# A tenth expert-weight buffer on the residual rows' place, parts round ten buffers, and half of the register loads moved into the expert loop

## The chip, the cores and the metric

The kernel runs on one core of one Trainium2 chip. The metric is the device time of one execution in microseconds (us). The kernel before took 1118.8 us, the median of three runs (1118.19 to 1122.3).

## The reference

One layer of a streaming encoder is computed for 512 prompt tokens and 8 x 16 sample tokens, 640 tokens of width 1024 in all. Sparse attention and stick-breaking attention are merged, projected and added to the input: `x = x + g1 * mix`. These are the residual rows. Then comes the part in which the change lies, a mixture of 16 experts:

```
h = rms_norm(x, norm2_g) * (1 + sc2) + sh2
for e in range(16):
    hidden = silu(h @ w_gate[e]) * (h @ w_up[e])      # 1024 -> 512
    y = y + gates[:, e:e+1] * (hidden @ w_down[e])    # 512 -> 1024
x = x + g2 * y
```

`gates` is zero but for two experts of each token. Each expert has three weight matrices of 1024 x 512 floats (2 MB each, 6 MB an expert, 96 MB in all). Everything is f32.

## The kernel before

**Staging of the expert phase.** Each expert's weights come as three parts of 2 MB: part `w` = 0 and 1 hold halves of gate and up, part 2 holds down. Part `w` of expert `e` has the number 3e + w, 0 to 47. Nine buffers (`mw`) hold them. Expert `e` uses buffers 3(e % 3), +1 and +2, each with a semaphore `w_ld`. The buffers lie where earlier stages have finished: old weight slabs, the transposed features, the gate weights, and at the end of the scratch area.

**Units.** The token-expert pairs are laid out in units of 32 rows. Each expert has at least two units, and how many it has is known only at run time. The index of each expert's first unit stands in `unit_0`. TensorE reads it into registers by `value_load`, and a loop runs over the expert's units with these registers as its bounds. In each unit TensorE does the gate and up products (line 2143, 64 matmuls), turns the next unit's rows (line 2136, two transposes), does the down product of the unit before (line 2155, 32 matmuls), and turns the hidden rows (line 2149). GpSimd gathers each unit's rows from `h2_rows` (line 797) and a scale (line 800), and adds each unit's result onto `out_y` with an indirect DMA (line 839). The residual rows `x1` have been stored in `out_y` beforehand (line 786, five DMAs, semaphore `x1_st`).

**What sets the order of the weights.** SyncE issues all 48 parts in order (line 677). Parts 0 to 3 go when the merge of the branches is done with its weights. Parts 4 to 6 go when the output projection is done, and part 7 after the router's logits. Part 8 goes into the scratch area's end when `slots_ready`, the stores of `h2_rows`, the first gather `hx_ld[0]` and `unit_w_ready` have come. From part 9 on each part waits until its buffer was read: `gate_up_used` (counted by ScalarE at the end of an expert's units) for parts 0 and 1, and `down_used` (counted by VectorE at the first unit of the next expert) for part 2.

**Before the loop.** VectorE works out the units' places. When `unit_0` is there (`firsts_ready`, line 1532) TensorE loads 15 of its entries (line 2113). Then it waits for `entries_ready` (line 1549) and multiplies the tables that say which row goes in which slot (line 2118). From its result come `slots_ready`, and GpSimd's first gather. A second product (line 2125) gives the weights of the slots, `unit_w_ready` (line 1591), and ScalarE copies the first unit's rows (line 1110). At the head of the last expert TensorE makes one more load, from `unit_n` (line 2183).

Of the kernel before, what the change touches and what calls it, by code (L numbers as in the profile page):

```python
# [35 lines left out]
KD = D // P  # L36
SEQ = 512
DEC_B, DEC_S, PAST = 8, 16, 512
NT = SEQ // P + DEC_B * DEC_S // P
# [7 lines left out]
NE, NG, EPG = 16, 4, 4  # L47
# [16 lines left out]
UNITS = 2 * NE + 36  # L64
# [8 lines left out]
SLAB = 4096  # L73
NSLAB = 4
O_F = NSLAB * SLAB
O_QB = O_F + 5120
# [5 lines left out]
O_H = O_OB + 2560  # L82
# [6 lines left out]
O_TMP = O_ST + 180  # L89
N_TMP = 9830  # L90
# [55 lines left out]
def build(nc, a, o, scratch):  # L146

    ctx = ExitStack()
    with ctx:
        def sem(name):  # L150
            return ctx.enter_context(nc.semaphore(name))
# [4 lines left out]
        def view(at, n, pat=None, **dims):  # L156
            v = mem[:, at:at + n]
            return v if pat is None else v.rearrange(pat, **dims)
# [13 lines left out]
        slab_no = {s: n for n, s in enumerate(slabs)}  # L172
# [128 lines left out]
        for n, name in enumerate("p q r s m1 u v m2".split()):  # L301
# [29 lines left out]
        unit_n, unit_0, pairs = view(tb + 6, NE).bitcast(I32), view(tb + 22, NE).bitcast(I32), view(tb + 38, 1).bitcast(I32)  # L331
# [8 lines left out]
        assert rt + 330 + NE * (MOST - 2) <= O_TMP + 7168  # L340

        mw_at = [SLAB * (slab_no[("bra",)] % NSLAB), SLAB * (slab_no[("brb",)] % NSLAB), O_QB, O_QB + SLAB,
                 SLAB * (slab_no[("wo", 0)] % NSLAB), SLAB * (slab_no[("wo", 1)] % NSLAB), O_F, O_QB + 2 * SLAB, O_TMP + N_TMP - SLAB]
        assert O_QB + 3 * SLAB <= 33792 and rt + 330 <= O_TMP + N_TMP - SLAB
        mw = [view(i, SLAB) for i in mw_at]
        hx = [view(O_TMP + QUART * j, QUART) for j in range(2)]
# [28 lines left out]
        def by_k(w, c, n, k=KD):  # L375
            return w[:, c:c + n].rearrange("(k p) n -> p k n", k=k)

        def slab_moves(s, n):

            f, k8, k4 = slab[n % NSLAB], slab_k[n % NSLAB], slab_4[n % NSLAB]  # L380
            if s[0] == "ada":
                return [(k8, a["w_ada"][s[1]])]
            if s[0] == "in":
                w = 68 if s[1] == "kiwi" else 512
                return [(k8[:, :, 0:w], a[f"w_in_{s[1]}"])]
            if s[0] == "gl":
                return [(k8, by_k(w_in, D * s[1] + 512 * s[2], 512))]
            if s[0] == "bra":
                w = a["w_branch_a"][0].rearrange("(g r d) n -> g d r n", g=AKV, r=REP)
                return [(k4[HD * g:HD * g + HD], w[g]) for g in range(AKV)]  # L390
            if s[0] == "brb":
                return [(k4, by_k(a["w_branch_b"][0], 0, D, 4))]
            if s[0] == "wo":
                return [(k8, by_k(a["w_out"][0], 512 * s[1], 512))]
            if s[0] == "idx":
                return [(f[:, 0:2048], a["cache_idx_kT"])]
            if s[0] == "av":
                v = f.rearrange("p (b c n) -> p b c n", b=DEC_B, c=4)
                src = a["cache_a_v"][0].rearrange("b (c p) h d -> b p c (h d)", p=P)
                return [(v[:, b], src[b]) for b in range(DEC_B)]  # L400
            return b_moves(s[1], f[:, 0:2048], f[:, 2048:4096])

        def b_moves(b, keysT, vals):
            return [(keysT, a["cache_b_kT"][b]),
                    (vals.rearrange("p (c n) -> p c n", c=4), a["cache_b_v"][0, b].rearrange("(c p) h d -> p c (h d)", p=P))]
# [175 lines left out]
        mod_st, x1_st, idx_ready, cond_ready = sem("mod_st"), sem("x1_st"), sem("idx_ready"), sem("cond_ready")  # L581
# [2 lines left out]
        weights_ready, at_pos_ready, unit_w_ready = (sem(n) for n in "weights_ready at_pos_ready unit_w_ready".split())  # L584
        xb_ld = sem("xb_ld")
        gx_ld = [sem(f"gate_half_loaded{g}") for g in range(2)]
        w_ld = [sem(f"expert_part_loaded{i}") for i in range(9)]
        gate_up_used, down_used = sem("gate_up_used"), sem("down_used")
        wr_ld, tables_zero = sem("wr_ld"), sem("tables_zero")
        hx_ld, g2_ld, y_st = ([sem(f"{n}{j}") for j in range(2)] for n in ("rows_loaded", "scale_loaded", "rows_added"))  # L590
# [54 lines left out]
        @block.sync  # L645
        def _(sp):
            sp.dma_start(view(O_CF, NCF), a["const_f"]).then_inc(c_ld, 16)
            for t in range(NT):
                sp.dma_start(xt[:, t, :], xs if t == SMP else xp[P * t:P * t + P, :]).then_inc(tile_ld[t], 16)
            for n, s in enumerate(slabs):  # L650
                if n >= NSLAB:
                    sp.wait_ge(slab_used, n - NSLAB + 1)
                for dst, src in slab_moves(s, n):
                    sp.dma_start(dst, src).then_inc(slab_ld[n % NSLAB], 16)
                if s == ("b", 2):

                    sp.wait_ge(bv_done, NU)
                    sp.dma_start(kaT.rearrange("p b s -> p (b s)"), a["cache_a_kT"]).then_inc(ka_ld, 16)
                if s == ("b", XB - 1):

                    sp.wait_ge(av_done, NA)
                    for dst, src in b_moves(XB, xb[0], xb[1]):
                        sp.dma_start(dst, src).then_inc(xb_ld, 16)
                if n == NSLAB + 1:
                    sp.dma_start(view(O_CB, NCB // 2), a["const_b"]).then_inc(cb_ld, 16)
                if s == ("brb",):

                    sp.wait_ge(bv_done, NB)
                    sp.wait_ge(rows_st, 160)
                    for g in range(2):  # L670
                        sp.dma_start(gx[g], by_k(w_in, D * g + 512, 512)).then_inc(gx_ld[g], 16)

            def expert_part(e, w):

                k = 3 * (e % 3) + w
                src = a["w_exp_down"][0, ORDER[e]] if w == 2 else a["w_exp_gu"][ORDER[e], w]
                sp.dma_start(mw[k].rearrange("p (k n) -> p k n", k=4 if w == 2 else KD),
                             src.rearrange("(k p) n -> p k n", p=P)).then_inc(w_ld[k], 16)

            sp.wait_ge(merge_read, 1)
            for w in range(3):
                expert_part(0, w)
            expert_part(1, 0)
            sp.wait_ge(wo_done, 1)
            expert_part(1, 1)
            expert_part(1, 2)
            expert_part(2, 0)
            sp.wait_ge(e_in, 1)
            expert_part(2, 1)  # L690
            sp.wait_ge(slots_ready, 1)
            sp.wait_ge(h2_st[0], 48)
            sp.wait_ge(h2_st[1], 32)
            sp.wait_ge(hx_ld[0], 16)
            sp.wait_ge(unit_w_ready, 1)
            expert_part(2, 2)
            for e in range(3, NE):
                for w, part_used in enumerate((gate_up_used, gate_up_used, down_used)):
                    sp.wait_ge(part_used, e - 2)
                    expert_part(e, w)  # L700

            def hold(sm, val):
                sp.wait_ge(sm, val)
                sp.sem_inc(held["sp"], 1)

            n = nc.sync.value_load(pairs[0:1, 0:1], min_val=1, max_val=PAIRS)
            for j in range(2):
                hold(y_st[j], n * 16 + 16)
                hold(hx_ld[j], n * 16 + 48 - 16 * j)
                hold(g2_ld[j], n * 16 + 16)  # L710
# [925 lines left out]
        def _(pe):  # L1636
            mm, tr = nc.tensor.matmul, nc.tensor.transpose

            def slab_wait(s):
                n = slab_no[s]  # L1640
                pe.wait_ge(slab_ld[n % NSLAB], landed[n])
                return n % NSLAB
# [108 lines left out]
            n = slab_wait(("in", "qb"))  # L1751
# [14 lines left out]
            n = slab_wait(("idx",))  # L1766
# [336 lines left out]
            for t in range(NT - 1):  # L2103
                k = NT - 1 - t
# [4 lines left out]
            for t in range(NT):  # L2109
                last = mm(b[:, 0:NE], ones_b, sel_b[:, t, :], start=(t == 0), stop=(t == NT - 1))  # L2110
            filled("cnt", last)
            pe.wait_ge(firsts_ready, 1)
            firsts = [0] + [nc.tensor.value_load(unit_0[0:1, e:e + 1], min_val=2 * e, max_val=UNITS - 2 * (NE - e))
                            for e in range(1, NE)]
            pe.wait_ge(entries_ready, 1)
            b = may_fill("slots")
            for c in range(2 * NT):
# [40 lines left out]
                last.then_inc(down_full, 1)  # L2158

            def parts(e):  # L2160
                return [mw[3 * (e % 3) + w].rearrange("p (k n) -> p k n", k=4 if w == 2 else KD) for w in range(3)]

            def last_down(u, e):
                pe.wait_ge(w_ld[3 * (e % 3) + 2], 16 * (e // 3 + 1))
                hold(hidT_done, u)
                hold(yj_ready, u + 1)
                down(parts(e)[2])
# [11 lines left out]
            pe.wait_ge(hx_ready, 1)  # L2179
            turn_x()  # L2180
            for e in range(NE):
                if e == NE - 1:
                    n = nc.tensor.value_load(unit_n[0:1, e:e + 1], min_val=2, max_val=MOST + 1)
                    firsts.append(firsts[e] + n)
                for w in range(2):
                    pe.wait_ge(w_ld[3 * (e % 3) + w], 16 * (e // 3 + 1))
                unit(firsts[e], e, e - 1 if e else None)
                with pe.Fori(firsts[e] + 1, firsts[e + 1]) as u:
                    unit(u, e, e)
            last_down(firsts[NE], NE - 1)  # L2190

# [55 lines left out]
```

## Time and profile before

| | |
|---|---|
| median of three runs | 1118.8 us |
| the profiled execution, its own time | 1114.54 us |
| its span, first to last instruction | 1112.7 us |
| TensorE busy (PE) | 1001.7 us, 90% |
| TensorE weight loads busy (PEld, beside PE) | 603.9 us, 54% |
| VectorE, GpSimd, ScalarE busy | 380.9, 254.8, 229.1 us |
| DMA | 215.5 MB, mean 194 GB/s over the span |
| line 2143, gate and up products | 178.7 us, 3072 matmuls = 48 units of 64 |
| line 2155, down products | 92.8 us, 1536 matmuls |

Times in the views count from the span's start. The expert loop runs from 793 us to 1101 us. A row of the timeline gives start, duration, engine, line and operation, and in brackets how long the engine was idle before and what ended it.
### The profile page before, as it was taken

How to read it: one execution, taken by the hardware profiler on the slowest of the kernel's cores; microseconds unless marked ns; L12 is line 12 of the kernel's file. 1: busy time of each engine (PE TensorE's matmuls, PEld its weight loads, DVE VectorE, ACT ScalarE, POOL GpSimd, SP SyncE). 2: the span in 40 equal slices, each digit the busy share in tenths (PEclk: the TensorE clock that was granted, in tenths of full speed). 3: DMA queues.
4: the chain of work that ended last, by engine and by line, in shares of the span. 5: the costliest groups of instructions: out<-in, count | busy, mean ns of one | idle time of the engine just before them, and what ended most of it. 6: DMA issues, size and time to landing. Idle time of an engine off the chain costs nothing.

```text
span 1112.7 us, 23212 instructions
## 1 busy us (share of the span) xinstructions
PE 1001.7 (90%) x9004; PEld 603.9 (54%) x9009; DVE 380.9 (34%) x927; ACT 229.1 (21%) x478; POOL 254.8 (23%) x351
## 2 busy tenths in 40 slices
PE   5999999998988978899999998991699999998995
PEld 4445764455754655577677763441455555554552
DVE  4000838976757744200000002337222222121221
ACT  5011222016654424200000001111111011011110
POOL 1000110211000000030000001001266566565665
PEclk9999999999989999999999999995699999999998
DMA  9543544327020048870040009219399999999963
GB/s 383 219 161 118 212 177 195 118 85 259 1 76 1 2 151 303 250 233 10 1 151 1 0 1 351 86 42 394 127 358 375 376 375 374 379 371 378 373 214 62
DMA packets 80341, 215.50 MB, mean 194 GB/s; under 512 B 6525, under 2 KB 16813, under 8 KB 76546
## 3 DMA queue, kind: packets, MB, share of 16 engines
q1 hardware_dynamic: 63424, 179.12, 43.0%
q0 software_dynamic: 16816, 35.18, 11.2%
q8 instruction: 60, 0.98, 0.4%
q14 instruction: 23, 0.19, 0.1%
q10 hardware_dynamic: 18, 0.04, 0.0%
HBM read 198.85 MB, written 15.46 MB: 193 GB/s over the span
## 4 chain that ended last, share of the span: by engine, by line
PE 72%; DMA 12%; DVE 6%; ACT 4%; issue 4%; SPq 1%; POOL 0%; POOLq 0%; DVEq 0%; ACTq 0%
PE ps L2030 12%; PE ps L2143 11%; PE ps L1709 10%; DMA mem<-in_w_exp_gu 8%; PE ps L2041 6%; PE ps L2155 5%; PE ps L2085 4%; PE ps L1737 3%; PE ps L1756 3%; DMA mem<-in_w_in_qa 2%; PE ps L1832 2%; PE ps L1670 2%; DMA mem<-in_x_sample 1%; ACT mem L997 1%; PE ps L2136 1%
## 5 line engine op out<-in xcount | busy, mean ns | idle before, releaser
L2143 PE MATMUL ps<-mem 128*32 128x256 f32 x3072 | 178.7, 385 | 9.6 <-DMA mem<-in_w_exp_gu 8.5
L2030 PE MATMUL ps<-mem 128*128 128x320 f32 x512 | 139.2, 432 | 1.1 <-DVEq L1390 1.1
L2143 PEld LDWEIGHTS ps<-mem 128*32 128x32 f32 x3072 | 98.5, 111 | 73.2 <-issue 13.7
L2030 PEld LDWEIGHTS ps<-mem 128*128 128x128 f32 x512 | 97.2, 190 | 41.7 <-issue 1.3
L1709 PE MATMUL ps<-mem 128*128 128x512 f32 (+1 forms) x320 | 113.3, 514 | 1.8 <-ACT mem L957 0.9
L773 POOL TENSOR_TENSOR mem<-mem 128x320 f32<-128x320 f32 x16 | 13.8, 860 | 380.4 <-DVEq L1426 380.4
L2155 PE MATMUL ps<-mem 128*32 128x256 f32 x1536 | 92.8, 382 | 1.4 <-DVE mem L1602 1.4
L1709 PEld LDWEIGHTS ps<-mem 128*128 128x128 f32 x320 | 54.1, 190 | 58.6 <-issue 58.6
L839 POOL DMA_INDIRECT out_y<-mem x48 | 76.9, 1602 | 37.7 <-issue 22.9
L1423 DVE TENSOR_TENSOR mem<-mem,ps 128x320 f32<-128x320 f32 x32 | 15.6, 487 | 192.8 <-PE ps L2041 192.8
L2085 PE MATMUL ps<-mem 128*128 128x512 f32 x160 | 72.3, 608 | 2.1 <-POOL mem L773 2.1
L1614 DVE TENSOR_TENSOR mem<-mem,ps 128x128 f32<-128x128 f32 x48 | 13.8, 287 | 172.6 <-ACT mem L1124 169.4
L2041 PE MATMUL ps<-mem 128*128 128x320 f32 x256 | 70.3, 433 | 0.1
L797 POOL DMA_INDIRECT mem<-h_rows,mem x53 | 51.3, 968 | 75.0 <-DVEq L1573 26.4
L1124 ACT ACTIVATE mem<-ps 128x128 f32<-128x128 f32 x48 | 13.3, 277 | 247.4 <-PE ps L2143 247.4
L2155 PEld LDWEIGHTS ps<-mem 128*32 128x32 f32 x1536 | 45.0, 109 | 34.2 <-issue 9.5
L2041 PEld LDWEIGHTS ps<-mem 128*128 128x128 f32 x256 | 48.6, 190 | 20.7 <-issue 0.6
L800 POOL DMA_INDIRECT mem<-mod_rows,mem x50 | 49.2, 984 | 15.2 <-issue 13.1
L1067 ACT ACTIVATE mem<-ps 128x320 f32<-128x320 f32 x32 | 14.0, 437 | 185.8 <-PE ps L2030 185.8
L2085 PEld LDWEIGHTS ps<-mem 128*128 128x128 f32 x160 | 30.4, 194 | 38.7 <-issue 38.7
L1608 DVE SCALAR_TENSOR_TENSOR mem<-ps,mem 128x256 f32 x48 | 23.2, 484 | 72.6 <-PE ps L2155 68.9
L1248 DVE MAX8 mem<-mem 128x8 f32<-128x644 f32 (+3 forms) x65 | 41.0, 631 | 2.2 <-DVE mem L1252 0.2
(304 smaller groups left out, 1195.0 us busy)
## 6 DMA issues: line engine op xcount, KB each, us to landing
mem<-in_w_exp_gu SPq DMA_DIRECT2D x32, 2048.0 KB, 26.0
mem<-in_w_exp_down SPq DMA_DIRECT2D x16, 2048.0 KB, 23.9
mem<-in_w_ada SPq DMA_DIRECT2D x12, 2048.0 KB, 12.6
mem<-in_cache_b_kT SPq DMA_DIRECT2D x8, 1024.0 KB, 6.8
mem<-in_cache_b_v SPq DMA_DIRECT2D x8, 1024.0 KB, 9.7
mem<-in_w_in_gl SPq DMA_DIRECT2D x4, 2048.0 KB, 14.1
mem<-in_w_out SPq DMA_DIRECT2D x2, 2048.0 KB, 10.3
out<-mem POOLq DMA_DIRECT2D x10, 256.0 KB, 2.3
```

Source lines behind the costliest of these rows:

```text
L797: pool.indirect_dma_start(hx[j], None, h2_quarts, bass.IndirectOffsetOnAxis(ap=at, axis=0)).then_inc(hx_ld[j], 16)
L800: pool.indirect_dma_start(g2_rows[j], None, mod_quarts, bass.IndirectOffsetOnAxis(ap=at, axis=0)).then_inc(g2_ld[j], 16)
L839: pool.indirect_dma_start(y_quarts, bass.IndirectOffsetOnAxis(ap=idx_out[j][:, 1:2], axis=0), yj[j], None, compute_op=ALU.add).then_inc(y_ ...
L1248: step(v.max(top8, sc))
L1709: last = mm(b[:, 0:w], hT[:, k, P * t:P * t + P], slab_k[n][:, k, 0:w], start=(k == 0), stop=(k == KD - 1))
L1737: last = mm(b, hT[:, k, P * t:P * t + P], slab_k[n_qa][:, k, :], start=(k == 0), stop=(k == KD - 1))
L1756: last = mm(b[:, 0:320], slab_k[n][:, k, P * m:P * m + P], hT[:, k, 320 * h:320 * h + 320], start=(k == 0), stop=(k == KD - 1))
L2030: last = mm(b[:, 0:320], w[:, k, P * (m % 4):P * (m % 4) + P], hT[:, k, 320 * h:320 * h + 320], start=(k == 0), stop=(k == KD - 1))
L2041: last = mm(b[:, 0:320], slab_4[slab_no[s_] % NSLAB][:, k, P * m:P * m + P], rows_of[:, k, 320 * h:320 * h + 320], start=(k == 0), stop=(k ...
L2085: last = mm(b, mergedT[:, k, P * t:P * t + P], slab_k[sn][:, k, :], start=(k == 0), stop=(k == KD - 1))
L2143: last = mm(bank(1)[UNIT * h:UNIT * h + UNIT, 0:2 * P], x_, parts(e)[h // 2][:, k, 2 * P * (h % 2):2 * P * (h % 2 + 1)], start=(k == 0), s ...
L2155: last = mm(bank(7)[UNIT * n_:UNIT * n_ + UNIT, 0:QUART], hidT[:, UNIT * h:UNIT * h + UNIT], w[:, h, QUART * n_:QUART * n_ + QUART], start ...
```

## The change

The list of buffers gets a tenth place, at `O_H` (20 KB in each partition, of which 16 KB are used). There the residual rows `x1` lie until they are stored. It stands ninth in the list, and the end of the scratch area becomes the tenth. The parts go round all ten buffers in order: part 3e + w lies in buffer (3e + w) % 10. Part 8 now waits for `x1_st` (all five stores landed) and goes to the new buffer. Part 9 takes the place and the waits that part 8 had. From part 10 on part m waits for the use of part m - 10, where it was m - 9.

The register loads of `unit_0` are split. Eight (experts 1 to 8) stay where all 15 were. The other seven stand at the heads of experts 8 to 14 in the loop, each for the expert after it.

```diff
-                 ... O_F, O_QB + 2 * SLAB, O_TMP + N_TMP - SLAB]
+                 ... O_F, O_QB + 2 * SLAB, O_H, O_TMP + N_TMP - SLAB]
+        NMW = len(mw_at)
...
-        w_ld = [sem(f"expert_part_loaded{i}") for i in range(9)]
+        w_ld = [sem(f"expert_part_loaded{i}") for i in range(NMW)]
...
             def expert_part(e, w):
-                k = 3 * (e % 3) + w
+                k = (3 * e + w) % NMW
...
             expert_part(2, 1)
+            sp.wait_ge(x1_st, 16 * NT)
+            expert_part(2, 2)
             sp.wait_ge(slots_ready, 1)
             sp.wait_ge(h2_st[0], 48)
             sp.wait_ge(h2_st[1], 32)
             sp.wait_ge(hx_ld[0], 16)
             sp.wait_ge(unit_w_ready, 1)
-            expert_part(2, 2)
-            for e in range(3, NE):
-                for w, part_used in enumerate((gate_up_used, gate_up_used, down_used)):
-                    sp.wait_ge(part_used, e - 2)
-                    expert_part(e, w)
+            expert_part(3, 0)
+            for m in range(NMW, 3 * NE):
+                before = m - NMW
+                sp.wait_ge(down_used if before % 3 == 2 else gate_up_used, before // 3 + 1)
+                expert_part(m // 3, m % 3)
...
+            EARLY = 9
             firsts = [0] + [nc.tensor.value_load(unit_0[0:1, e:e + 1], min_val=2 * e, max_val=UNITS - 2 * (NE - e))
-                            for e in range(1, NE)]
+                            for e in range(1, EARLY)]
...
+            def part_wait(e, w):
+                pe.wait_ge(w_ld[(3 * e + w) % NMW], 16 * ((3 * e + w) // NMW + 1))
...
             for e in range(NE):
+                if EARLY <= e + 1 < NE:
+                    firsts.append(nc.tensor.value_load(unit_0[0:1, e + 1:e + 2], min_val=2 * e + 2,
+                                                       max_val=UNITS - 2 * (NE - e - 1)))
                 if e == NE - 1:
                     n = nc.tensor.value_load(unit_n[0:1, e:e + 1], min_val=2, max_val=MOST + 1)
                     firsts.append(firsts[e] + n)
                 for w in range(2):
-                    pe.wait_ge(w_ld[3 * (e % 3) + w], 16 * (e // 3 + 1))
+                    part_wait(e, w)
```

## Rows read from the trace of the kernel before

**Rows 1.** Page part 2, 40 slices: TensorE and DMA busy, in tenths

```profile
PE   5999999998988978899999998991699999998995
DMA  9543544327020048870040009219399999999963
```

**Rows 2.** Stretches: engines' busy us, granted clock, DMA share, GB/s

```profile
774.00:780.00 6.00, 0.00 (x0) 0.00 (x0) 4.68 (x12) 1.27 (x1) 0.00 (x0) 0.50 1.03 388
781.00:791.00 10.00, 6.26 (x30) 5.69 (x30) 4.21 (x17) 0.00 (x0) 2.03 (x2) 0.50 0.09 26
800.00:807.00 7.00, 5.92 (x99) 3.66 (x99) 0.94 (x3) 2.44 (x6) 1.13 (x2) 1.00 0.12 20
865.00:1060.00 195.00, 188.32 (x3048) 101.73 (x3044) 40.19 (x122) 21.38 (x62) 119.63 (x152) 0.99 1.06 375
```

**Rows 3.** Waits of TensorE, 793 to 1101: us in total, times, longest

```profile
PE ps L2143 <- DMA mem<-in_w_exp_gu: 8.5, 4, 3.2
```

**Rows 4.** Timeline of TensorE in the loop

```profile
864.69 3.66 PE L2143 MATMUL ps<-mem 128*32 128x256 f32 x64 [1.81 <-DMA mem<-in_w_exp_gu]
926.19 3.66 PE L2143 MATMUL ps<-mem 128*32 128x256 f32 x64 [0.60 <-DMA mem<-in_w_exp_gu]
947.39 5.04 PE L2143 MATMUL ps<-mem 128*32 128x256 f32 x64 [2.88 <-DMA mem<-in_w_exp_gu]
1006.77 3.66 PE L2143 MATMUL ps<-mem 128*32 128x256 f32 x64 [3.20 <-DMA mem<-in_w_exp_gu]
1073.66 3.66 PE L2143 MATMUL ps<-mem 128*32 128x256 f32 x64
1079.74 3.66 PE L2143 MATMUL ps<-mem 128*32 128x256 f32 x64
```

**Rows 5.** Timeline of SyncE's queue, weight parts

```profile
791.49 0.37 SPq L677 DMA_DIRECT2D mem<-in_w_exp_down  x1
805.88 0.99 SPq L677 DMA_DIRECT2D mem<-in_w_exp_gu  x2
977.59 11.80 SPq L677 DMA_DIRECT2D mem<-in_w_exp_gu  x2
```

**Rows 6.** Chain that ended last, 750 to 812 and 850 to 1113

```profile
776.29 1.41 DVE mem L1547
777.76 3.65 issue
781.41 1.87 PE ps L2118 x10
785.31 2.76 DMA mem<-h_rows,mem
792.12 6.70 DMA mem<-h_rows,mem
...
978.00 28.33 DMA mem<-in_w_exp_gu
```

**Rows 7.** Line 2113, then line 2183: ns min/median/max, first and last start

```profile
L2113 PEldq TENSOR_LOAD <-mem x15: 295/301/488, 771.4 to 780.7; - x15
L2183 PEldq TENSOR_LOAD <-mem x1: 297/297/297, 1078.7 to 1078.7; - x1
```

**Rows 8.** Line 786, the stores of the residual rows: starts, landing

```profile
L786 POOL DMA_DIRECT2D out_y<-mem x5: 532/534/534, 756.2 to 758.3; - x5
DMA to landing us min/median/max: 10.2/13.0/15.9
```

**Rows 9.** Timelines of VectorE and ScalarE ahead of the loop

```profile
778.94 0.17 DVE L1557 CAST mem<-mem 128x16 int32<-128x16 f32 x1
783.30 0.23 DVE L1563 COPY mem<-ps 128x68 f32<-128x68 f32 x1 [4.20 <-PE ps L2118]
791.17 0.23 DVE L1591 COPY mem<-ps 128x68 f32<-128x68 f32 x1 [2.98 <-PE ps L2125]
791.43 0.42 ACT L1110 ACTIVATE mem<-mem 128x256 f32<-128x256 f32 x1 [12.38 <-DVE mem L1591]
```

More of the change, by code:

```diff
@@ L342, in build @@
         mw_at = [SLAB * (slab_no[("bra",)] % NSLAB), SLAB * (slab_no[("brb",)] % NSLAB), O_QB, O_QB + SLAB,
-                 SLAB * (slab_no[("wo", 0)] % NSLAB), SLAB * (slab_no[("wo", 1)] % NSLAB), O_F, O_QB + 2 * SLAB, O_TMP + N_TMP - SLAB]
+                 SLAB * (slab_no[("wo", 0)] % NSLAB), SLAB * (slab_no[("wo", 1)] % NSLAB), O_F, O_QB + 2 * SLAB, O_H, O_TMP + N_TMP - SLAB]
+        NMW = len(mw_at)
         assert O_QB + 3 * SLAB <= 33792 and rt + 330 <= O_TMP + N_TMP - SLAB
@@ L2160, in parts @@
             def parts(e):
-                return [mw[3 * (e % 3) + w].rearrange("p (k n) -> p k n", k=4 if w == 2 else KD) for w in range(3)]
+                return [mw[(3 * e + w) % NMW].rearrange("p (k n) -> p k n", k=4 if w == 2 else KD) for w in range(3)]
+            def part_wait(e, w):
+                pe.wait_ge(w_ld[(3 * e + w) % NMW], 16 * ((3 * e + w) // NMW + 1))
             def last_down(u, e):
-                pe.wait_ge(w_ld[3 * (e % 3) + 2], 16 * (e // 3 + 1))
+                part_wait(e, 2)
                 hold(hidT_done, u)
```

## The prediction

> **What bounds the kernel now.** First I read the page's slices. TensorE is full through the last third, and the DMA engines are full there too, but for an idle stretch just ahead of it and the very end [rows 1]. So two resources are close to full at once, and the question is which of them the other waits for. The table of stretches answers for the DMA: from 865 to 1060 us its share is 1.06 at 375 GB/s [rows 2]. The list of waits answers for TensorE: over the whole loop it waits for expert weights four times, 8.5 us in all [rows 3]. The timeline shows where: 1.81, 0.60, 2.88 and 3.20 us, the last one ending at 1006.77 [rows 4]. After the third the pass took 5.04 us instead of 3.66, so that wait cost 1.4 us more. Together 9.9 us. After 1006.77 TensorE never waits for weights again and the units follow each other every 6.08 us to the end, as from 1073.66 to 1079.74 [rows 4]. So the end is set by one landing: that of the part issued at 978.00, which lands 28.33 us later, at 1006.33 [rows 6]. It belongs to expert 12: part 8 goes at 791.49 and the pair at 805.88 are parts 9 and 10; the pair at 977.59 is the tenth such pair, parts 36 and 37 [rows 5]. Whatever moves the landing of part 37 moves the end, up to the 9.9 us that TensorE could save.
>
> Ahead of the loop the DMA idles while the work on the units' places runs: share 0.09 from 781 to 791 and 0.12 from 800 to 807 [rows 2]. Buffers are full there, so SyncE has nothing to issue. That stretch is set by a chain of small steps, and the chain shows a hole in it: 3.65 us of "issue" from 777.76 to 781.41 [rows 6]. In it TensorE's queue is still working through its 15 register loads, the last of which starts at 780.7 [rows 7].
>
> **The change part by part.**
>
> **The seven loads taken out ahead of the loop.** The 15 loads start from 771.4 to 780.7, so one takes 9.3 / 14 = 0.66 us [rows 7]. Eight of them end at 771.4 + 8 x 0.66 = 776.7, before VectorE is done with the tables at 777.7 (line 1547, [rows 6]). So the product of line 2118 starts when the tables are there, at about 777.9 instead of 781.4: 3.5 us sooner. What is late next is VectorE, and it isn't: it is free at 779.1 and would get the product at 783.3 - 3.5 = 779.8 [rows 9]. All that follows hangs on this: the first gather at 781.8 for 785.31, the slots' weights at 787.7 for 791.17, ScalarE's first copy at 787.9 for 791.43 [rows 9].
>
> **The same loads inside the loop.** One load at an expert's head exists already, at 1078.7 [rows 7]. The unit behind it starts at 1079.74, 6.08 us after the one before [rows 4], so it cost nothing: TensorE's queue is ahead of the array by more than that load. The seven new ones stand in the same place. I take 0. Without that cover each costs 0.66 us. Five of the seven, at the heads of experts 8 to 12, come ahead of the wait that is left at expert 12 (below), which would absorb their 3.3 us. The two at the heads of experts 13 and 14 come behind it, so the bound is 2 x 0.66 = 1.3 us.
>
> A rule of the Trainium skill ("DMA: Bandwidth & Descriptors", section "Latency and other measured facts") speaks against splitting the batch: it gives such a load a floor of about 600 ns and says that the compiler unrolls four of them to spread that floor. By it a load apart would cost more than one in the batch. Here the batch spreads nothing (0.66 us for each of 15, [rows 7]), so the split loses nothing by that rule.
>
> **The wait for the stores of the residual rows.** The five stores are issued from 756.2 to 758.3 and land at most 15.9 us later [rows 8], by 774.2. Queued behind this wait on SyncE are part 8 and the waits that were there before, none of which is met before the first gather lands, so it delays nothing. If it were later, the idle stretches would still take both parts.
>
> **The tenth buffer.** Part 8 is issued at 774 instead of 791. The DMA engines are full with earlier parts to about 780 and then idle [rows 2], so part 8 moves at 781 to 787. Part 9 takes the old place of part 8. When the loop's releases begin (805.88 before, [rows 5]) the stream starts with part 10 where it started with part 9, and each release that let part m go now lets part m + 1 go. So up to part 37 the full stretch has 28 parts to move where it had 29, beside the same gathers, for the same 33 units come before that landing. One part is 2.097 MB, at 375 GB/s 5.6 us [rows 2]. Bounds: 5.4 us at the 388 GB/s of the stretch with weights alone [rows 2], and 6.9 us if one takes the pace in the loop with the gathers in it, (1006.33 - 805.88) / 29 [rows 5, 6]. I take 5.6, since the gathers don't get fewer.
>
> **What the new traffic collides with.** Part 8 now runs beside the first gather. That gather took 2.76 us on idle engines, and one beside a weight part took 6.70 [rows 6]. Issued at 781.8 it lands between 784.6 and 788.5, and is needed at 787.9. That is 0 to 0.6 us of the 3.5 given back; I take 0.6. In the worst case the gathers take it all.
>
> **Sum.** The loop and its releases start 3.5 - 0.6 = 2.9 us sooner, and from there the landing of part 37 is 5.6 us sooner: 8.5 us. TensorE can follow: it could gain 2.9 + 9.9 = 12.8. So three of the four waits go (expert 9's weights would let it start at 947.4 - 8.5 = 938.9, and TensorE comes at 947.4 - 2.88 - 2.9 - 2.4 = 939.2, [rows 4]), and at expert 12 a wait of 12.8 - 8.5 = 4.3 us stays. Later parts and their use move alike. The profiled execution took 1114.54 us, 1.8 more than its span of 1112.7; it would take 1106.0. The median of the runs is 4.3 us higher than it. Nothing in the rows says why, so I take the difference as staying: 1118.8 - 8.5 = 1110.3 us.
>
> **The rivals.**
>
> *The clock falls at the wait that is left.* After the wait of 2.88 us the pass took 5.04 us, after that of 3.20 us 3.66 [rows 4]. One cost 1.4 us and the other nothing. A wait of 4.3 us is longer than both, so it may: gain 7.1, 1111.7 us. The Trainium skill ("TensorE: Matmul & The Clock Gate", section "HAM oscillation — how this bites in real kernels") says that a wait for data can put the clock back to half; one of these two waits agrees.
>
> *The gathers eat the early start.* If the first gather has to wait behind part 8 (787 + 2.76) and the next ones are slowed alike, the 3.5 us are gone and 5.6 remain: 1113.2. For it speaks the 6.70 us row; against it that this row already is one of a gather beside a part, and loses only 0.6.
>
> *Part 37 is not the bound any more.* If the stream gets ahead by 9.9 us or more, all waits go and the gain is TensorE's 12.8 to 13.4: 1105.4 to 1106.0. It needs one part to be worth 9.9 us, and the largest price from rows is 6.9. Later releases leave SyncE no room for more.
>
> *Slower: the loads empty TensorE's queue.* Each of the seven would leave the array idle for its 0.66 us, and the clock would fall as after the third wait, 1.4 us more: 2.04 us each. The five up to expert 12 cost 10.2, of which the wait of 4.3 absorbs its length, the last two 4.1: 10.0 lost against 8.5 gained, 1120.3 us. It decides from 1.83 us a load (7 x 1.83 - 4.3 = 8.5). The load at 1078.7 with no gap behind it speaks against it.
>
> *The change doesn't do what it says.* If the full stretch has no fixed rate but is paced by the releases (SyncE issues at 977.59 only when the buffer is free), the buffer would bring little and the 2.9 remain: 1115.9. The DMA share of 1.06 speaks against it.
>
> **How the numbers follow.** Forecast 0.50 (1108.5 to 1111.5 for itself: the part at 6.9 us, or the loads' 1.3 exposed); clock 0.13; gathers 0.17; all waits gone 0.09; paced by releases 0.07; slower 0.04. The range goes from 1105, where every wait is gone, to 1116, where the start's gain is gone, the part is worth 5.4, the clock falls (1.4) and two loads show (1.3): a gain of 2.7. About 0.5%, 5.6 us, can be told from no change. More than that is gained in the forecast, the clock and the all-gone cases and in about a quarter of the gathers' (1113.2 is right at it): 0.76. No change: 0.20. Slower by more: 0.04, taking the loads' case at its worst.
>
> **What would show it.** Right: the product of line 2118 starts within 0.3 us of the tables' end; eight loads ahead of it, seven single ones with no gap behind; a part issued near 774; the weights' pair after the stretch of places 2.9 us sooner; one wait for weights of about 4 us at expert 12 and next to none before. Wrong: waits of 2 us or more at experts 8 or 9, gaps behind the loads, a first unit no sooner than 792, or the DMA idle inside the loop.

## The result, and the profile after

The changed kernel takes 1110.5 us, the median of five runs (1107.9 to 1113.2), the kernel before 1119.2 in the same series. The ratio is 0.992, with a 95% interval of 0.989 to 0.994: 8.8 us faster. 1110.3 was predicted. The profiled execution is the fastest of the five: its own time is 1107.89, its span 1106.1.

Ahead of the loop, first the register loads and then the chain that ended last (start, us, what). Lines move by a few from kernel to kernel: line 2122 is the old 2118, line 1550 the old 1547, and the gate and up products stand on line 2147 (2143 before):

```profile
L2117 PEldq TENSOR_LOAD <-mem x8: 295/306/488, 771.3 to 776.0; - x8
L2190 PEldq TENSOR_LOAD <-mem x7: 301/303/323, 919.1 to 1053.9; - x7
```

```profile
776.20 1.41 DVE mem L1550
777.72 1.90 PE ps L2122 x10
...
781.64 5.19 DMA mem<-h_rows,mem
...
967.33 31.12 DMA mem<-in_w_exp_gu
```

The hole of 3.65 us [rows 6] is gone: the product starts 0.1 us after the tables. The last row is the landing that sets the end now, at 998.45, where it was 1006.33.

SyncE's queue (start, us of the issues) shows part 8 at 773.85. The row of 787.82 joins parts 9 and 10; its end less one issue of 0.37 puts part 10 at 802.4. The next row is part 11:

```profile
773.85 0.37 SPq L678 DMA_DIRECT2D mem<-in_w_exp_down  x1
787.82 14.94 SPq L678 DMA_DIRECT2D mem<-in_w_exp_gu  x2
802.80 0.58 SPq L678 DMA_DIRECT2D mem<-in_w_exp_down  x1
```

The stretches show where part 8 went: the DMA share from 781 to 788 is 0.70, where from 781 to 791 it was 0.09 [rows 2]. In the loop it is 1.06 at 375 GB/s as before. The last row, right behind the wait, shows a mean granted clock of 0.72, that is part of the stretch at 1.2 GHz and part at 2.4:

```profile
781.00:788.00 7.00, 4.53 (x20) 4.34 (x20) 3.18 (x13) 0.24 (x1) 2.04 (x2) 0.50 0.70 273
797.00:803.00 6.00, 5.40 (x91) 3.43 (x95) 0.94 (x3) 1.45 (x3) 1.13 (x2) 1.00 0.10 25
865.00:1000.00 135.00, 129.49 (x2096) 69.96 (x2096) 28.67 (x86) 14.58 (x42) 86.26 (x109) 0.99 1.06 375
998.50:1004.00 5.50, 5.21 (x66) 2.85 (x66) 0.00 (x0) 0.06 (x1) 0.18 (x1) 0.72 1.06 378
```

Of the four waits for weights [rows 3, 4] one is left, at expert 12, and it is longer. First the list of waits, then TensorE's timeline: the first unit, two units around a head with a load (920.20, expert 8), the unit behind the wait and the next one:

```profile
PE ps L2147 <- DMA mem<-in_w_exp_gu: 5.5, 1, 5.5
```

```profile
789.70 5.43 PE L2147 MATMUL ps<-mem 128*32 128x256 f32 x64 [0.72 <-DVE mem L1601]
...
914.01 3.66 PE L2147 MATMUL ps<-mem 128*32 128x256 f32 x64
920.20 2.15 PE L2147 MATMUL ps<-mem 128*32 128x256 f32 x36
...
998.79 5.00 PE L2147 MATMUL ps<-mem 128*32 128x256 f32 x64 [5.47 <-DMA mem<-in_w_exp_gu]
1006.21 3.66 PE L2147 MATMUL ps<-mem 128*32 128x256 f32 x64
```

Behind it the pass takes 5.00 us and the next unit starts 7.42 us later instead of 6.08: 1.3 us for the clock. So between this trace and the first one of before the gain is 6.6 us and not 8.8. The second trace of before, below, shows how far single executions lie apart.

### The profile page after: what moved, and what is told of

It reads as the page before. It is cut to its first block, busy times and chain, and to the rows that moved or that the text cites. A ratio compares the mean times of both kernels' runs of the same rounds, so it can differ in the third digit from the quotient of the medians.

```text
span 1106.1 us, 23217 instructions
## 1 busy us (share of the span) xinstructions
PE 1003.7 (91%) x9009; PEld 603.6 (55%) x9009; DVE 381.1 (34%) x927; ACT 229.2 (21%) x478; POOL 255.7 (23%) x351
## 4 chain that ended last, share of the span: by engine, by line
PE 77%; DMA 7%; DVE 7%; ACT 4%; issue 3%; POOL 0%; SPq 0%; POOLq 0%; ACTq 0%; DVEq 0%
PE ps L2147 14%; PE ps L2033 12%; PE ps L1712 10%; PE ps L2159 7%; PE ps L2044 6%; PE ps L2088 4%; PE ps L1740 3%; PE ps L1759 3%; DMA mem<-in_w_exp_gu 3%; DMA mem<-in_w_in_qa 2%; PE ps L1673 2%; PE ps L2140 1%; DMA mem<-in_x_sample 1%; PE ps L1835 1%; DMA mem<-h_rows,mem 1%
```

## The experiments

**The buffer alone.**

```diff
-            EARLY = 9
+            EARLY = NE
```

> The change with all 15 register loads ahead of the loop, as before. Theory (the two parts add up): the loop starts as in the kernel before (second unit at 801.4 us), the landing that ends the wait at expert 12 comes 4.5 to 5.6 us sooner than before, time 4.5 to 5.6 us under the kernel before (1113.6 to 1114.7). Rival (the buffer brings little without the earlier start, the stream being paced by releases): less than 2 us, 1117 or more.

Measured: 1113.65 us (1110.5 to 1114.8), ratio 0.995 (0.993 to 0.997), 5.5 us under before. The chain and TensorE's timeline:

```profile
777.39 3.66 issue
...
970.09 31.10 DMA mem<-in_w_exp_gu
```

```profile
1001.53 4.91 PE L2147 MATMUL ps<-mem 128*32 128x256 f32 x64 [5.45 <-DMA mem<-in_w_exp_gu]
```

The hole of the loads is back, and the landing comes at 1001.19, 5.1 us sooner than in the first trace of before. So the buffer alone brings about what one part was reckoned at, 5.6 us. The rival (under 2) falls.

**The loads alone.** The kernel before with nine buffers, and the two load edits of the change (`EARLY = 9`, seven loads at the heads).

> The kernel before, nine buffers, with the seven loads moved into the loop. Theory: second unit at 797.9 us, every release and so the stream 3.5 us sooner, the four waits for weights unchanged at 8 to 9 us, time 3.0 to 3.5 us under the kernel before (1115.7 to 1116.2). Rival (an earlier start only makes TensorE wait longer, for the stream does not start sooner): waits of 12 us and no gain, 1119.

Measured: 1116.89 us, ratio 0.998 (0.997 to 1.000), 2.3 us under before, less than expected; the interval allows 0.2 to 3.7 us. The waits for weights were expected to stay at 8 to 9 us and are 11.4, the longest of them 7.40 us at expert 12. Here the gate and up products stand on line 2144. The list of waits, the timeline of the first units, then the stretch 799 to 803 of this kernel and in a fence of its own that of the changed one:

```profile
PE ps L2144 <- DMA mem<-in_w_exp_gu: 11.4, 4, 7.4
```

```profile
789.72 6.54 PE L2144 MATMUL ps<-mem 128*32 128x256 f32 x64 [0.72 <-DVE mem L1598]
799.04 5.31 PE L2144 MATMUL ps<-mem 128*32 128x256 f32 x64
807.35 3.01 PE L2144 MATMUL ps<-mem 128*32 128x256 f32 x52 [0.31 <-issue]
```

```profile
799.00:803.00 4.00, 3.96 (x44) 2.20 (x48) 0.29 (x1) 0.00 (x0) 0.67 (x2) 0.57 0.13 37
```

```profile
799.00:803.00 4.00, 4.00 (x74) 2.46 (x70) 0.00 (x0) 1.30 (x2) 0.06 (x1) 1.00 0.13 33
```

The first unit starts at 789.72, as it should. But in this execution the second and third start 9.32 and 8.31 us after the one before, where it was 8.20 and 6.66 with the change (from 789.70 to 797.90 to 804.56): the clock is 0.57 in that stretch against 1.00. The stream then starts at 805.18, only 0.7 us sooner than before, and part 37 lands at 1007.24, between the two traces of before (1006.33 and 1009.73). So in this trace most of the early start went into longer waits, which is what the rival said (though the median is not its 1119), and it doesn't show what the start is worth with nine buffers.

The slow second unit doesn't come from the nine buffers. The trace of half of the down parts, below, starts like the change and shows it too:

```profile
799.71 5.08 PE L2149 MATMUL ps<-mem 128*32 128x256 f32 x64
```

```profile
799.00:803.00 4.00, 3.67 (x37) 1.80 (x41) 0.84 (x3) 0.00 (x0) 1.13 (x2) 0.57 0.14 37
```

Of the seven traces with the early start these two show it, and none of the three with all loads ahead of the loop (before twice, the buffer alone). What brings it, and whether the early start makes it likelier, stays open. The loads are better priced beside the tenth buffer: from the buffer alone to the change the stream's start goes from 805.3 to 802.4, the landing of part 37 from 1001.19 to 998.45, and the median from 1113.65 to 1110.5, 3.2 us.

**Part 8 late.**

```diff
             sp.wait_ge(x1_st, 16 * NT)
-            expert_part(2, 2)
...
             sp.wait_ge(unit_w_ready, 1)
+            expert_part(2, 2)
             expert_part(3, 0)
```

> The change with part 8 issued together with part 9, after unit_w_ready, instead of at 774 us. Theory (the idle stretch to the first releases at 802 us has room for both, 788 + 2 x 5.4 = 799): first gather lands in under 3.5 us instead of 5.19, the time is that of the change within 1.5 us (1109 to 1112). Rival (it is the early issue that pays): one part later, 4.5 to 5.6 us slower than the change, 1115 to 1116.

Measured: 1111.24 us, ratio 0.993 (0.991 to 0.995). SyncE's queue issues parts 8 and 9 at 788.57 and 789.00, and the stretch 799 to 803 shows that the DMA moves them in the second idle time (share 1.01):

```profile
788.57 0.37 SPq L678 DMA_DIRECT2D mem<-in_w_exp_down  x1
789.00 14.24 SPq L678 DMA_DIRECT2D mem<-in_w_exp_gu  x2
```

```profile
799.00:803.00 4.00, 4.00 (x73) 2.50 (x66) 0.00 (x0) 0.84 (x1) 0.18 (x1) 1.00 1.01 381
```

The time is that of the change. So it isn't the early issue of part 8 that pays, but the place for it. This also settles the collision: with the change the first unit starts 29.43 us after part 7's issue (760.27), here, with part 8 out of the first gather's way, 29.45 (761.01 to 790.46). The collision costs nothing up to there. The first gather did get longer with the change, 5.19 us for 2.76 [rows 6], but it lands at 786.8, and ScalarE takes its rows at 787.8. With part 8 late SyncE waits for `unit_w_ready` for another 3.3 us after the first gather's landing, so that came at about 785.2, 2.8 us after the gather's start at 782.40 (an estimate from these two), under the 3.5 expected.

**Eleven buffers.** Free pieces at three places (1024 columns behind the buffer at `O_F`, 1024 behind the one at `O_H`, 2048 on dead constants) make one more buffer, filled by three DMAs. Its first part goes right behind part 9.

```diff
-        NMW = len(mw_at)
+        NMW = len(mw_at) + 1
+        SPLIT = len(mw_at)
+        split_at = [(O_F + SLAB, 2), (O_H + SLAB, 2), (O_CB, 4)]
...
             expert_part(3, 0)
+            expert_part(3, 1)
...
-                pe.wait_ge(w_ld[(3 * e + w) % NMW], 16 * ((3 * e + w) // NMW + 1))
+                m = 3 * e + w
+                pe.wait_ge(w_ld[m % NMW], (48 if m % NMW == SPLIT else 16) * (m // NMW + 1))
```

> The change with an eleventh buffer made of three free pieces, its first part issued behind part 9. Theory (each part moved into the idle stretch ahead of the loop is worth 4.5 to 5.6 us while a wait is left at expert 12): the wait of 5.5 us at expert 12 shrinks under 1.5 us, the slow unit behind it goes, 4.5 to 6.8 us under the change, 1103.7 to 1106. Rival (the gathers of the first units wait behind the extra part): second unit 2 us or more later than 797.9, gain over the change under 2 us.

Measured: 1101.40 us (1099.3 to 1104.0), ratio 0.985 (0.983 to 0.987). It beats both kernels: 17.8 us under before, 9.1 under the change, more than the 4.5 to 6.8 expected. Its profiled execution (own time 1101.27) is 6.6 us under that of the change, which is the wait and the slow unit behind it, 5.5 + 1.3; the rest of the 9.1 lies within the intervals. Part of it may be the clock, for behind the wait at expert 12 its fall costs 2.9 us and not 1.3 in two other traces of the change's loop (part 8 late, all loads in the loop). The waits of TensorE from 780 us on, the first three of six, and two stretches. In this kernel the gate and up products stand on line 2161; lines 2143, 2167 and 2173 are the old 2125, 2149 and 2155, and DVEq is VectorE's queue:

```profile
PE ps L2143 <- DVEq L1598: 3.3, 1, 3.3
PE ps L2167 <- DVE mem L1631: 2.2, 2, 2.0
PE ps L2173 <- DVE mem L1619: 1.4, 1, 1.4
```

```profile
797.00:803.00 6.00, 5.12 (x83) 3.26 (x87) 0.94 (x3) 1.46 (x3) 1.13 (x2) 1.00 0.98 367
865.00:1000.00 135.00, 134.96 (x2199) 72.76 (x2191) 29.33 (x88) 15.28 (x44) 86.11 (x110) 1.00 1.06 375
```

None of the six waits is for weights. The idle stretch ahead of the first releases is full (0.98 where it was 0.10), and TensorE is busy for 134.96 of 135 us. The second unit is no later for it (798.2 against 797.9).

**All loads in the loop.**

```diff
-            EARLY = 9
+            EARLY = 2
```

> The change with 14 of the 15 loads in the loop (heads of experts 1 to 14) and one ahead of it. Theory (with eight loads ahead the product already waits for the tables, and a load at a head is covered by TensorE's queue): first unit no sooner than with the change (789.7 us), time within 1.5 us of it (1109 to 1112). Rival (each load taken out ahead still pays 0.66 us): 4 to 5 us under the change, 1106.

Measured: 1108.99 us, ratio 0.990 (0.987 to 0.992), the time of the change. The first unit starts 29.42 us after part 7's issue (761.93 to 791.35). Eight loads were already few enough; the tables end last. But one of the loads in the loop is not covered: ahead of the third unit, at the head of expert 1, TensorE stands idle for 0.97 us, where it was 0.31 with the change. That is the full 0.66 us of a load. The wait for weights, 4.9 us instead of 5.5, takes it up:

```profile
PE ps L2147 <- DMA mem<-in_w_exp_gu: 4.9, 1, 4.9
PE ps L2147 <- issue: 1.0, 1, 1.0
```

At the other heads the units are 6.08 to 6.14 us apart.

**Four loads at each head.** Where the change has one load at the heads of experts 8 to 14 there are four of the same.

```diff
-                    firsts.append(nc.tensor.value_load(unit_0[0:1, e + 1:e + 2], min_val=2 * e + 2,
-                                                       max_val=UNITS - 2 * (NE - e - 1)))
+                    for again in range(4):
+                        n = nc.tensor.value_load(unit_0[0:1, e + 1:e + 2], min_val=2 * e + 2,
+                                                 max_val=UNITS - 2 * (NE - e - 1))
+                    firsts.append(n)
```

> The change with four loads in place of one at each of the seven heads (experts 8 to 14), three of them without use. Theory (TensorE's queue covers about 0.75 us at a head, so 4 x 0.66 = 2.65 us leave a gap of 1.9 us at each head without a wait): gaps of 1.5 to 2.3 us at heads 8 to 11, 13 and 14, no wait or a short one left at expert 12, time 6 to 9 us above the change (1116 to 1120). Rival (the queue covers the loads whatever their number): no gaps, 1110.5.

Measured: 1120.88 us, ratio 1.002 (1.000 to 1.003), 10.4 us above the change, a little more than expected. The waits, and TensorE's timeline at the head of expert 14:

```profile
PE ps L2147 <- issue: 13.5, 8, 2.0
```

```profile
1065.18 5.35 PE L2147 MATMUL ps<-mem 128*32 128x256 f32 x64 [1.82 <-issue]
1070.46 0.44 PE L2140 MATMUL ps<-mem 128*128 128x128 f32 x2
...
1072.95 3.42 PE L2147 MATMUL ps<-mem 128*32 128x256 f32 x57
```

The gaps are there, 1.9 us at each of the seven heads, expert 12 too, where they have taken the place of the wait for weights. What I had left out is the clock: behind this gap the pass takes 5.35 us, and the next unit comes 7.77 us later, 1.7 more than 6.08. It is so at three of the seven heads (experts 8, 10 and 14); behind the other four gaps the pass takes 3.66 us. That makes up the sum: 13.2 us of gaps and three times 1.7, less the wait of 5.5 and the 1.3 behind it, are 11.5 us, and the two profiled executions differ by 12.0. So in the full loop TensorE's queue covers one load and not four.

**Half of each down part.**

```diff
-                sp.dma_start(mw[k].rearrange("p (k n) -> p k n", k=4 if w == 2 else KD),
-                             src.rearrange("(k p) n -> p k n", p=P)).then_inc(w_ld[k], 16)
+                half = w == 2 and e > 0
+                dst = mw[k].rearrange("p (k n) -> p k n", k=4 if w == 2 else KD)
+                src = src.rearrange("(k p) n -> p k n", p=P)
+                sp.dma_start(dst[:, 0:2] if half else dst, src[:, 0:2] if half else src).then_inc(w_ld[k], 16)
```

> The change with only the first half of each down part loaded from expert 1 on; the down products read what lay in the buffer's other half, so that part of the computation is left out. Theory (the expert phase is bound by the transfers, and without waits by TensorE): no wait for weights in the loop, units 6.08 us apart throughout, the same time as with eleven buffers, 1100 to 1103. Rival (the waits are paced by releases): the wait at expert 12 stays over 3 us, 1108 or more.

Measured: 1102.35 us, ratio 0.984 (0.982 to 0.986), no wait for weights. With a sixth of the bytes gone the loop runs as with eleven buffers and no faster: this is TensorE's own time, and eleven buffers reach it. The slow second unit of this trace was shown above.

**The kernel before, once more.**

> The kernel before, unchanged, for a second trace, since its first profiled execution (1114.5 us) was 4.7 us faster than the median of its runs. Theory (the executions differ by the rate of the transfers in the loop): the waits for weights add up to more than the 8.5 us of the first trace, by about what its time is longer. Rival (they differ ahead of the loop): the same waits, and a later first unit than 793.4 us.

Measured: 1119.53 us. Neither holds alone: the waits are longer, but by 0.9 us and not by 5, and the first unit is later (795.65). The rate in the loop is the same, 376 GB/s from 865 to 1060 where it was 375 [rows 2]. The timeline of SyncE from part 6 on, then of TensorE at the third and fourth wait, and the landing in the chain:

```profile
752.59 11.74 SPq L677 DMA_DIRECT2D mem<-in_w_exp_gu  x2
793.77 0.37 SPq L677 DMA_DIRECT2D mem<-in_w_exp_down  x1
808.03 0.99 SPq L677 DMA_DIRECT2D mem<-in_w_exp_gu  x2
```

```profile
948.86 5.32 PE L2143 MATMUL ps<-mem 128*32 128x256 f32 x64 [2.21 <-DMA mem<-in_w_exp_gu]
...
1010.08 5.35 PE L2143 MATMUL ps<-mem 128*32 128x256 f32 x64 [4.76 <-DMA mem<-in_w_exp_gu]
1017.85 2.37 PE L2143 MATMUL ps<-mem 128*32 128x256 f32 x40
```

```profile
979.75 29.98 DMA mem<-in_w_exp_gu
```

Part 8 goes at 793.77, 2.3 us later than in the first trace, from a delay that is already there ahead of the loop. The waits add up to 9.4 us instead of 8.5. And the clock falls behind the last wait too: the unit behind it comes 7.77 us later (1010.08 to 1017.85), where the first trace had 6.09. So the first trace was a lucky one, by 2.3 us ahead of the loop, 0.9 in waits and about 2 in clock. Where the 2.3 us come from is open.

## Why the prediction was right

**The loads ahead of the loop: right, and nothing was given back up to the first unit.** 3.5 us were reckoned, 0.6 of it lost to the gather. From part 7's issue to the first unit it takes 32.99 us in the first trace of before, 32.95 in the second and 33.03 with the buffer alone, against 29.43 with the change and 29.44, 29.45 and 29.42 in the loads alone, part 8 late and all loads in the loop. That is 3.55 us, the same beside part 8 and without it. The 0.6 was the safe end of a bound, and the gather's landing at 786.8 lay inside it. Behind the first unit some is lost in another way: the second one follows after 8.20 us with the change and after 7.82 with the buffer alone, where the first pass was quicker (5.06 us for 5.43). So the stream starts 2.9 us sooner than with the buffer alone, and that this is the 2.9 of the sum is luck.

**The tenth buffer: right in mechanism and size.** Both ends of the stream can be read: the issue of its first part at the first release, and the landing of part 37.

| kernel | stream from | part 37 lands | stretch | parts |
|---|---|---|---|---|
| before | 805.88 | 1006.33 | 200.5 | 29 |
| before again | 808.03 | 1009.73 | 201.7 | 29 |
| loads alone | 805.18 | 1007.24 | 202.1 | 29 |
| change | 802.4 | 998.45 | 196.1 | 28 |
| buffer alone | 805.3 | 1001.19 | 195.9 | 28 |
| part 8 late | 802.9 | 998.86 | 196.0 | 28 |
| all loads in the loop | 803.7 | 999.69 | 196.0 | 28 |

The means are 201.4 and 196.0. One part less is worth 5.4 us, the lower bound of the prediction's 5.4 to 6.9, where 5.6 was taken. Single pairs scatter: the two first traces give 4.4. The prediction argued from the DMA share of 1.06 that the stretch is moved bytes. The share alone doesn't show it, for with eleven buffers it is 1.06 too and nothing waits. Half of the down parts shows it: with a sixth fewer bytes, the same buffers and the same rule for the releases, the wait is gone.

**What stays late: right in place, a little short in size.** Three of the four waits went, and the one at expert 12 stayed, with 5.5 us instead of 4.3: between the two first traces TensorE starts 0.8 us sooner than reckoned (793.37 to 789.70, 3.7 for 2.9), and the landing comes 7.9 us sooner for 8.5. That would make 5.7, and the two heads below take 0.2 of it.

**The clock: the rival came too.** It was given 0.13, and with it 1111.7. The clock did fall behind the wait in the trace after, by 1.3 us, and so it did in the buffer alone (1.3), part 8 late and all loads in the loop, where it cost 2.9 each (the next unit 9.00 and 8.98 us later), twice the 1.4 of the prediction. But it falls behind waits of before as well, once in the first trace (1.4) and twice in the second (1.7 each). The means are 2.1 and 2.4 us, so it hardly moves the difference. The prediction took its count of slow units from one execution; a second one counts differently. For the profiled execution the sum said 1106.0 and it took 1107.89: the landing's 7.9 less the clock's 1.3 are its gain of 6.6. That the 8.5 hits the median's 8.8 so well is partly luck.

**The loads in the loop: right for the change.** Of the seven heads two show a longer distance, 6.19 us (914.01 to 920.20) and 6.15 us instead of 6.08, so 0.2 us in all where 0 was taken. With four loads a head the slower rival does come true, with a gap at each head and a slow clock at three. With all loads in the loop one head pays the full 0.66 us.

**The other rivals.** Pacing by releases falls with the buffer alone and with half of the down parts. "All waits gone" needed more than one part, as was said, and a second part brings it.

## What to carry to other kernels

When a stream of transfers and the engine that uses it are both nearly full, find the one landing that sets the end. Then count the bytes that must move between the last idle stretch of the DMA and that landing: each buffer more takes one part out of that stretch, and is worth about its transfer time until the last wait is gone. A load of a register cost next to nothing here (0 to 0.1 us) where the engine's queue was ahead of the array, and its full 0.66 us where it wasn't; so move such loads into the full loop, one at a time and not several together.

## What the runs showed of the hardware

- TensorE's clock does not follow from a gap's length alone. Behind waits of 2.88, 2.21, 4.76, 4.86, 5.39, 5.45, 5.47 and 7.40 us it fell and the pass took 4.91 to 6.58 us; behind one of 3.20 us it didn't (3.66 us). Of the seven gaps with four loads a head it fell behind three of 1.82 to 1.84 us (granted clock 0.68 in the pass) and not behind four of 1.87 to 1.97 us (1.00 behind those at experts 9 and 11), nor behind one of 1.81 us in the kernel before [rows 4].
- A gather of rows on otherwise idle DMA engines took 2.76 us and beside one weight part 5.19. Others beside weight parts took 6.70 [rows 6], 6.95 and 7.14 us (before, the buffer alone, the change).
- A buffer in three pieces, filled by three DMAs of 0.5 to 1 MB, serves the matmuls as well as one in one piece: the units stay 6.08 us apart, but for 6.19 and 6.16 at two heads, as with the change.
